# The post-norm boundaries of a six-layer transformer kernel: when banks are taken, where x is turned, and the order of VectorE's updates

## The edit

In `boundary` (VectorE) the multiplications by the gain for tile 1 and the first of the later updates, `post` of column block 2 and tile 0, move ahead of the xlo of tile 1. In `two_tiles` (TensorE) each column block takes its two banks when its own first piece comes, and no longer all blocks ahead of the first. The turns of x at the head of the next projection are spread: the first pair of tile 0 before piece 0, the second pair before piece 2, all four of tile 1 before piece 3 (of tile 0), where they used to stand before piece 0 (all four of tile 0) and after piece 3. `entry_post` begins one step later, and the spread of x4 keeps its place. In the first layer two of four turns move from before the first piece to the step after it.

```diff
@@ VectorE, boundary
         self.post(src, root, out, 1, 1)
+        for nb in nbs:
+            self.gain(src, nb, 1, root, gpost, loaded)
+        self.post(src, root, out, 2, 0)
         for i in range(4):
             self.x_lo2(norm, i, 1, name)
-        for nb in nbs:
-            self.gain(src, nb, 1, root, gpost, loaded)
-        for nb in (2, 3):
-            for tt in range(2):
-                self.post(src, root, out, nb, tt)
+        for nb, tt in ((2, 1), (3, 0), (3, 1)):
+            self.post(src, root, out, nb, tt)
         self.used += 4
@@ TensorE, two_tiles
-    def two_tiles(self, name, tiles, ready, lhs=None, between=None):
+    def two_tiles(self, name, tiles, ready, lhs=None, turn=None):
         for tt in range(2):
-            for n, (tag, b, ti, k0, starts, ends) in enumerate(tiles):
+            for n, (tag, ti, k0, starts, ends) in enumerate(tiles):
                 for hf in range(2):
+                    if starts and tt == hf == 0:
+                        self.acc(tag)
+                    b = [self.bank("acc", *tag, q) for q in range(2)]
                     if tt == 0:
+                        if turn:
+                            turn(2 * n + hf)
                         held.append(self.expect(name, ti, hf * HALF))
 ...
-            if tt == 0 and between:
-                between()
+
+    def acc(self, tag):
+
+        return [self.take("acc", "acc", *tag, q) for q in range(2)]
@@ TensorE, project
-        b = [self.take("acc", "acc", *tag, q) for q in range(2)]
         n = len(tiles)
         if head:
-            self.two_tiles(name, [(tag, b, tiles[i], 4 * i, i == 0, False) for i in range(2)], *head)
+            self.two_tiles(name, [(tag, tiles[i], 4 * i, i == 0, False) for i in range(2)], *head)
+            b = [self.bank("acc", *tag, q) for q in range(2)]
+        else:
+            b = self.acc(tag)
@@ TensorE, entry_tile and head
-    def entry_tile(self, norm, tag, tt):
+    def entry_tile(self, norm, tag, tt, parts):
         m = self.m
-        for i in range(4):
+        for i in parts:
             b = self.take("ps", "normed", norm, i, tt)
             self.wait_ge("x_post", tag, i // 2, tt)
 ...
-        return lambda k, tt: ("xlo", norm, k, tt), None, lambda: self.entry_tile(norm, tag, 1)
+        def turn(piece):
+            if piece == 2:
+                self.entry_tile(norm, tag, 0, (2, 3))
+            if piece == 3:
+                self.entry_tile(norm, tag, 1, range(4))
+
+        return lambda k, tt: ("xlo", norm, k, tt), None, turn
@@ TensorE, entry_first (first layer) and entry_post
     def entry_first(self):
+        for i in range(2, 4):
+            self.x_turn("x0", i, "x_in")
         yield
 ...
     def entry_post(self, norm, tag):
+        yield
         for i in range(4, 8):
             self.x_turn(norm, i, "x_post", tag)
             yield
         if norm == "x4":
-            for i in range(7):
+            for i in range(6):
                 yield
             self.spread(norm)
@@ TensorE, out_part: the blocks 2 and 3 no longer take their banks together
-            k, blocks = ks[0], []
-            for nb in (2, 3):
-                b = [self.take("acc", "acc", tag, part, nb, q) for q in range(2)]
-                blocks.append(((tag, part, nb), b, nb * 4 + k, 4 * k, True, True))
-            self.two_tiles(name, blocks, lambda c, tt: ready(c))
+            k = ks[0]
+            self.two_tiles(name, [((tag, part, nb), nb * 4 + k, 4 * k, True, True) for nb in (2, 3)],
+                           lambda c, tt: ready(c))
@@ TensorE, layer1
-        for i in range(4):
+        for i in range(2):
             self.x_turn("x0", i, "x_in")
@@ TensorE, the three ends of a layer (x3, x4 and x5 alike)
-        self.entry_tile("x3", "l3", 0)
+        self.entry_tile("x3", "l3", 0, (0, 1))
```

More of the change, by code:

```diff
@@ L2598, in project @@
         if tail:
-            self.two_tiles(name, [(tag, b, tiles[i], 4 * i, i == 0, i == n - 1) for i in range(n - tail, n)],
+            self.two_tiles(name, [(tag, tiles[i], 4 * i, i == 0, i == n - 1) for i in range(n - tail, n)],
                            lambda k, tt: ready(k), lhs)
@@ L3188, in layer4 @@
             self.out_part("nsa_out", n, "nsa_out", [n], lhs, held=n == 3)
-        self.entry_tile("x5", "l4", 0)
+        self.entry_tile("x5", "l4", 0, (0, 1))
         self.bg(self.entry_post("x5", "l4"))
@@ L3294, in ffn @@
         if layer == 0:
-            self.entry_tile("x4", "f0", 0)
+            self.entry_tile("x4", "f0", 0, (0, 1))
             self.bg(self.entry_post("x4", "f0"))
```

## The computation

```python
for layer in range(DEPTH):                       # DEPTH = 2
    j = layer // 2
    u = rmsnorm(h, norm_g[layer, 0])
    m = even_mixer(u, ...) if layer % 2 == 0 else nsa_mixer(u, ...)   # ends with o @ w_out
    h = h + rmsnorm(m, norm_g[layer, 1])
    u = rmsnorm(h, norm_g[layer, 2])
    h = h + rmsnorm(swiglu(u, w_gu[layer], w_down[layer]), norm_g[layer, 3])

def rmsnorm(x, g):
    return x * rsqrt(mean(x * x, axis=-1) + 1e-6) * g
def swiglu(u, w_gu, w_down):
    gate, up = split(u @ w_gu, 2, axis=-1)
    return (silu(gate) * up) @ w_down
```

## Baseline

| | before |
|---|---|
| time, median of 3 (lowest to highest) | 3488.1 us (3488.09 to 3490.67) |
| profiled execution, its own time | 3486.12 us |
| its span | 3484.3 us |
| mean granted TensorE clock | 0.99 |
| TensorE matmul busy | 98% |
| VectorE busy | 56% |
| ScalarE busy | 45% |
| chain that ended last: TensorE / VectorE / ScalarE | 93% / 4% / 2% |

### Profiler output for the unedited kernel

One profiled execution on the slowest core, in us unless ns is written; L12 is line 12 of the kernel. 1 busy time (PEld: TensorE's weight loads), 2 busy tenths in 40 slices (PEclk: granted clock), 3 DMA queues, 4 the chain that ended last, 5 costly groups with the idle time before them and its releaser, 6 DMA issues.

```text
span 3484.3 us, 44924 instructions
## 1 busy us (share of the span) xinstructions
PE 3400.7 (98%) x18960; PEld 2964.9 (85%) x18960; DVE 1948.3 (56%) x2505; ACT 1578.8 (45%) x2163; POOL 74.8 (2%) x74
## 2 busy tenths in 40 slices
PE   9999999999999989889999999999999899999998
PEld 9989988888988988778888888889997788888887
DVE  5764665476754647665454444564567644444445
ACT  5563454455542524454444444453455544444443
POOL 0000000000002020000000000000000000000000
PEclk9999999999999999999999999999999999999999
DMA  6455454555442413345555555555433455555554
GB/s 247 169 203 176 164 179 165 181 188 187 173 145 85 161 65 126 133 145 194 193 184 203 182 193 193 181 203 178 148 111 120 151 188 193 181 199 189 191 181 157
DMA packets 83370, 592.79 MB, mean 170 GB/s; under 512 B 9248, under 2 KB 9760, under 8 KB 12512
## 3 DMA queue, kind: packets, MB, share of 16 engines
q1 hardware_dynamic: 80880, 576.24, 47.5%
q0 software_dynamic: 2288, 13.67, 1.1%
HBM read 587.77 MB, written 2.10 MB: 169 GB/s over the span
## 4 chain that ended last, share of the span: by engine, by line
PE 93%; DVE 4%; ACT 2%; issue 1%; DMA 0%; POOL 0%; SPq 0%; POOLq 0%; DVEq 0%; ACTq 0%
PE ps L2518 91%; DVE wlo L1409 1%; ACT whi L604 1%; PE ps L3273 1%; PE ps L2628 1%; PE ps L3248 0%; DVE xlo L1545 0%; ACT sq L614 0%; DVE xres L1666 0%; DVE l L1735 0%; DMA xres<-in_x 0%; DVE l L1718 0%; DVE l L1714 0%; DVE l L1713 0%; DVE l L2322 0%
## 5 line engine op out<-in xcount | busy, mean ns | idle before, releaser
L1409 DVE TENSOR_TENSOR wlo<-raw,whi 128x1024 fp32r<-128x1024 f32 x1091 | 1316.0, 1223 | 1020.3 <-ACT whi L604 1018.7
L604 ACT ACTIVATE whi<-raw 128x1024 fp32r<-128x1024 f32 x1091 | 1130.7, 1055 | 928.8 <-PE ps L2518 817.2
L2518 PE MATMUL ps<-whi,xhi 128*128 128x512 f32 x2592 | 1031.4, 398 | 11.7 <-DVE xlo L1632 4.8
L2518 PE MATMUL ps<-whi,xlo 128*128 128x512 f32 x2592 | 1014.7, 391 | 0.0
L2518 PE MATMUL ps<-wlo,xhi 128*128 128x512 f32 x2592 | 1013.9, 391 | 0.0
L2518 PE MATMUL ps<-xhi,whi 128*128 128x256 f32 x2160 | 623.5, 289 | 0.0
L2518 PE MATMUL ps<-xhi,wlo 128*128 128x256 f32 x2160 | 613.1, 284 | 0.0
L2518 PE MATMUL ps<-xlo,whi 128*128 128x256 f32 x2160 | 613.0, 284 | 0.0
L2518 PEld LDWEIGHTS ps<-whi,xhi 128*128 128x128 f32 x2592 | 490.0, 189 | 112.8 <-issue 8.9
L2518 PEld LDWEIGHTS ps<-whi,xlo 128*128 128x128 f32 x2592 | 489.2, 189 | 104.4
L2518 PEld LDWEIGHTS ps<-wlo,xhi 128*128 128x128 f32 x2592 | 490.2, 189 | 98.4 <-issue 0.7
(11 more groups left out here) (347 smaller groups left out, 1790.9 us busy)
## 6 DMA issues: line engine op xcount, KB each, us to landing
raw<-in_ffn_gu SPq DMA_DIRECT2D x176, 1024.0 KB, 4.8
raw<-in_ffn_down SPq DMA_DIRECT2D x88, 1024.0 KB, 4.8
raw<-in_ab_in SPq DMA_DIRECT2D x64, 1024.0 KB, 4.9
raw<-in_ev_in SPq DMA_DIRECT2D x63, 1024.0 KB, 5.0
raw<-in_od_in SPq DMA_DIRECT2D x48, 1024.0 KB, 4.9
raw<-in_nsa_in SPq DMA_DIRECT2D x40, 1024.0 KB, 4.9
raw<-in_ev_out SPq DMA_DIRECT2D x16, 1024.0 KB, 4.9
raw<-in_od_out SPq DMA_DIRECT2D x16, 1024.0 KB, 4.9
```

What stands on the lines that cost most here:

```text
L604: self.e.activation(m.hi[i % NSPLIT][:, 0:w], m.raw[t % NRAW][:, off:off + w], ACT.Copy).then_inc(*self.up("hi", i))
L1409: self.e.tensor_tensor(m.lo[i % NSPLIT][:, 0:w], m.raw[t % NRAW][:, off:off + w], m.hi[i % NSPLIT][:, 0:w].bitcast(F32), SUB).then_inc(*se ...
L2518: return self.e.matmul(out, l, r, start=start, stop=stop, skip_group_check=True)
```

## Timing with the edit

Change in run time: -0.23%.

| | before | after |
|---|---|---|
| time, median (lowest to highest) | 3488.1 us (3486.6 to 3491.2), 11 runs | 3480.5 us (3479.1 to 3484.0), 11 runs |
| profiled execution, its own time | 3486.1 us | 3483.2 us |
| its span | 3484.3 us | 3481.4 us |
| mean granted TensorE clock | 0.99 | 0.99 |
| TensorE / VectorE / ScalarE busy | 98 / 56 / 45% | 98 / 56 / 45% |

The ratio is 0.9977, 95% interval 0.9968 to 0.9986: the change makes the kernel faster by about 8 us.

What follows compares the result with a forecast made beforehand. TensorE, 98% busy, was taken to bound the kernel, so only its waits at the three post-norms and the start could matter. 2.2 - 0.6 + 6 + 3 + 0.8 = 11.4 us, so 3477 us from 3488.1, range 3470 to 3484.

Steps and rivals of the forecast that it cites:

- The banks: Taking a column block's banks at its first piece drops two 1.7 us TensorE waits, keeping about 1.1 us each, 2.2 together.
- The wait for the second update: At the post-norms, TensorE's 8.7 us for the second token-wise update are mostly not won; minus 0.6 us in all.
- The wait for the later update: At the post-norms, the update comes some 1.5 us earlier and its turn one piece later; 6 of 7.4 us back.
- The clock: After the wait for the later updates, less lower-clock running by TensorE returns about 1 us at three places, 3 in all.
- The strongest way to be slower: Stops inside the head keep its 48 matmuls at the lower clock: 27 us cost, 3504 us; slower by over 0.2%: 0.05.
- The start: Two turns no longer precede the first piece; of 1.4 us in the second wait for x, some 0.8 stays won.

## Afterwards

### Why the prediction was right in its range and wrong in some of its terms

Forecast were 3477 us (3470 to 3484) and a gain of 11.4 us. Measured were 3480.5 us and a ratio of 0.9977 (0.9968 to 0.9986), a gain of 8 us. In what follows x3, x4 and x5 are the three post-norm boundaries, the head is the first four pieces of the projection behind one, gone through once for each token tile, and a turn is TensorE's transposing of x.

**The main cause.** At the post-norms VectorE stood idle (2.2 us at x3 and x4, 3.5 us at x5) in front of the low parts (xlo) of the second token tile, while updates of x that TensorE would soon wait for were still to do. The change fills that gap, as was forecast. Two of its parts do so, each by itself: with VectorE's new order alone the kernel took 3479.8 us, with the turns spread over the head alone 3479.9 us, and with everything 3480.5, all against 3488.1 to 3488.9 before. About half of the gain is waiting that no longer happens, the other half is clock: with VectorE's order alone TensorE's waits for the later updates fell from 7.4 us to 2.8, while that kernel's three post-norm stretches shrank by 9.0 us in all.

**The banks.** Forecast was that a column block which takes its PSUM banks at its own first piece drops a 1.7 us wait at two places, of which a wait for a split weight piece gives some back: 2.2 us in all. The waits came as forecast: 1.66 us became 0.56 at x3 and at x5. That this is time saved isn't shown: with the banks alone the kernel took 3488.3 us, and in its trace the stretch at x5 shrank by 0.8 us, while that at x3 shrank by 1.0 us, less than the 1.6 us by which its first 24 matmuls, which the change doesn't touch, happened to run faster.

**The wait for the second update.** Forecast was that of 8.7 us nothing comes back and 0.6 us is lost, as TensorE makes two pieces in it and then stands before the turns of token tile 1. Inside the three heads the waits were 10.1 us in all and became 9.1, so that 1.0 us came back and nothing was lost. What the step missed is that these earlier turns also close VectorE's gap. Beside VectorE's new order they add little, as was forecast (the kernels with both were 8 to 10 us faster than before, with VectorE's order alone 9), but alone they earn the same 9 us: they are one of two equal ways.

**The wait for the later update.** Forecast was that 6 of 7.4 us come back, since the update comes earlier and the turn one piece later. This is the term that was most mis-sized, and the step that failed is that it took the later turn for pure gain. The wait itself fell further, to 0.8 us. But turns that come one piece later also hold ScalarE, which makes the high parts of x ahead of its next weight pieces: at the last post-norm TensorE then waits 1.3 and 1.8 us for two pieces, and at x3 0.2 us for a third. Net 3.3 us came back. With these turns one step earlier again, the 3.1 us of waiting at the last post-norm went, 0.8 came, and the stretch took 2.7 us less.

**The clock.** Forecast was that a shorter wait returns about 1 us at each of three places, 3 us in all. The three stretches shrank by about 10.3 us, and the terms above sum to 1.0 + 3.3 + 2.2 = 6.5; the 3.8 us left are matmuls that ran at the higher of the two levels. TensorE's granted clock around x4, from 2280 to 2315 us, and around x5, from 2700 to 2760, was 0.95 and 0.91 before and 1.00 and 0.97 after. In the kernel before, some matmuls of 128x512 in each of the three heads stand 0.42 us apart and the others 0.23; in the changed kernel none does. The forecast looked only behind the wait for the later update. At x5 1.4 of the 3.8 us stand ahead of that wait, and VectorE's order alone got them back too at x5, but lost 1.6 us at the like place of x4, where 24 matmuls took 7.1 us and 5.5 before. So that part is in some measure the luck of one execution. The strongest way to be slower, that stops inside the head keep all its 48 matmuls at the lower clock, did not come about.

**The start.** Forecast was a gain of 0.8 us from two turns that no longer stand before the first piece. It did not come. TensorE did start 0.6 us earlier (10.59 us, not 11.18), but the two turns then take 0.8 us of it behind the first piece, and ScalarE, which idles 4.1 us for them, has the weight pieces 2 and 3 behind them. The seventh turn was done at 28.1 to 29.7 us in five traces of the old start and at 30.1 and 30.3 in two of the new, 1.3 us later by the means. About 1.0 of this is the number of slow matmuls at the start, 4 to 19 in the five and 20 and 22 in the two, which the change need not have caused; 0.3 us is left. The step looked at the engine that was waiting, and left out that the turns still have to be made, and what stands behind them in ScalarE's order.

**The sum.** By the traces the five terms came to 2.2 + 1.0 + 3.3 + 3.8 - 1.3 = 9.0 us, or 10.0 with the clock of the start set apart, where 2.2 - 0.6 + 6 + 3 + 0.8 were forecast. Misses went both ways and partly made up for each other, so the sum is nearer than its terms.

**What stays open.** 8 us were measured, and the interval, 5 to 11 us, holds the 9.0 and the 10.0. What the banks are worth, and whether the new start costs anything, no run settles. The fourth mixer took 250.4 us in three of seven traces and 252.0 in four; the code is the same, and from 2625 to 2640 us the granted clock was 1.00 in the three and 0.89 in the four.

### What to carry to other kernels

Where an engine in the middle has a gap, and another one soon waits for its backlog, look for every way to fill the gap, and count the ways as substitutes: here two gave 9 us each, and the kernels that have both were 8 to 10 us faster, not 18. An instruction that is moved later on one engine also moves what its consumer has queued behind it; read the consumer's order ahead of moving it. A part worth 1 to 2 us of 3500 doesn't show in the time of ten runs. It may show in the cut stretches of a trace, but only once the matmuls at the lower clock are counted and set apart, as they were worth 1.6 us in a single place here.

### What was not expected of the hardware

TensorE's clock rose at different points of the same start. In the kernel before, matmuls of 128x256 were 0.21 us apart up to 12.4 us and 0.12 after; with four turns put back ahead of the first piece of the changed kernel, the same 48 matmuls took 7.9 us in place of 6.6, and in the changed kernel the spacing changed only at 15.2 us. The granted clock reads 1.00 in all these windows, so here the spacing of the matmuls tells more than that column. The Trainium skill's page "TensorE: Matmul & The Clock Gate", in its section "What's actually happening", says that the number of slow matmuls at a kernel's start varies from run to run; these traces agree, with 4 to 22 of them.

The clock also fell after some 2.9 us waits and not after others. In the kernel before, matmuls stand 0.42 us apart right behind that wait at x5 (from 2738 us), but at x3 and x4 only behind the next long wait, of 2.7 and 2.1 us. The three kernels that have the 2.9 us wait (the one before, VectorE's order alone, the banks alone) have it nine times, and in four the slow matmuls came within 1.5 us. In the heads of the three kernels with both VectorE's order and the spread turns, where no wait ahead of the later turns is over 1.1 us, there was none at nine boundaries. A short wait is no guarantee: with the turns spread alone, slow matmuls followed a wait of 1.4 us at x3.

Two executions of one code also differ by 1.5 us around x3 and by 1.6 us in the fourth mixer, and a ledger by stretches has to set this apart before it credits a change.
